# Three gathers in flight: a landing wait before each table gather of the last two stages

**Trace summary.** One profiled execution on the slowest core, in us unless ns is written; L12 is line 12 of the kernel. 1 busy time (PEld: TensorE's weight loads), 2 busy tenths in 40 slices (PEclk: granted clock), 3 DMA queues, 4 the chain that ended last, 5 costly groups with the idle time before them and its releaser, 6 DMA issues.

```text
span 2284.4 us, 31321 instructions
## 1 busy us (share of the span) xinstructions
PE 2115.3 (93%) x12505; PEld 1554.0 (68%) x12505; DVE 1309.6 (57%) x2926; ACT 638.6 (28%) x1077; POOL 897.6 (39%) x821
## 2 busy tenths in 40 slices
PE   8999989999999999889999979899889899888887
PEld 8786879898898787688888865568778555411111
DVE  4865467767446556765978887679966233300000
ACT  4335432322245233432111114451111244300000
POOL 0510000000000000010556657767667777777774
PEclk9999999999999999899999999999999999999999
DMA  5110245444321311024899999989999999999997
GB/s 197 65 38 23 108 158 189 178 184 185 111 93 56 111 56 56 5 89 148 284 362 416 416 390 370 379 351 410 415 415 416 419 418 419 418 420 419 419 419 306
DMA packets 147057, 590.03 MB, mean 258 GB/s; under 512 B 16336, under 2 KB 16464, under 8 KB 134240
## 3 DMA queue, kind: packets, MB, share of 16 engines
q0 software_dynamic: 110592, 402.70, 44.0%
q1 hardware_dynamic: 35136, 178.80, 20.7%
q10 hardware_dynamic: 1184, 6.53, 0.8%
HBM read 584.29 MB, written 3.67 MB: 257 GB/s over the span
## 4 chain that ended last, share of the span: by engine, by line
PE 28%; DVE 13%; DMA 12%; POOL 10%; issue 6%; ACT 1%; DVEq 0%; POOLq 0%; ACTq 0%
DMA big<-vtab,big 7%; POOL big L2687 6%; PE ps L1166 5%; DVE cols L1996 5%; PE ps L561 5%; PE ps L563 4%; PE ps L562 4%; PE ps L1103 3%; PE ps L1116 3%; POOL hres L2687 2%; DMA big<-utab,cols 2%; DMA B2b<-utab,cols 1%; DMA hres<-vtab,big 1%; PE ps L952 1%; PE ps L1130 1%
## 5 line engine op out<-in xcount | busy, mean ns | idle before, releaser
L1103 PE MATMUL ps<-rowb,raw 128*128 128x256 f32 x2048 | 458.3, 384 | 20.2 <-DMA raw<-ucols 15.9
L1103 PEld LDWEIGHTS ps<-rowb,raw 128*128 128x128 f32 x2048 | 388.9, 192 | 86.3 <-DMA raw<-ucols 16.2
L1166 PE MATMUL ps<-big,cols 128*32 128x512 f32 x1392 | 370.7, 619 | 32.1 <-DMA big<-vtab,big 26.1
L2687 POOL DMA_INDIRECT big<-vtab,big x348 | 338.2, 972 | 119.4 <-issue 90.0
L2611 POOL TENSOR_TENSOR small<-small,cols 128x1 f32<-128x1 f32 (+3 forms) x33 | 28.8, 876 | 892.8 <-DVE small L1612 387.2
L1166 PEld LDWEIGHTS ps<-big,cols 128*32 128x32 f32 x1392 | 66.9, 110 | 231.6 <-DMA big<-vtab,big 162.3
L2687 POOL DMA_INDIRECT big<-utab,cols x139 | 180.7, 1300 | 84.4 <-issue 36.8
L1996 DVE CUSTOM_DVE_ANT_0 cols<-big 128x1024 bf16<-128x1024 f32 x139 | 168.0, 1226 | 45.2 <-DMA big<-utab,cols 38.5
L2535 ACT ACTIVATE Aj<-ps 128x512 f32<-128x512 f32 x64 | 67.9, 1067 | 398.3 <-PE ps L1103 398.3
L561 PE MATMUL ps<-xhb,whb 128*128 128x512 f32 (+1 forms) x432 | 167.4, 387 | 5.9 <-ACT fbig L2390 3.0
L1166 PE MATMUL ps<-hres,cols 128*32 128x512 f32 x392 | 157.8, 613 | 7.4 <-DMA hres<-vtab,big 6.8
(11 more groups left out here) (390 smaller groups left out, 4456.2 us busy)
## 6 DMA issues: line engine op xcount, KB each, us to landing
raw<-ucols SPq DMA_DIRECT2D x128, 512.0 KB, 6.7
raw<-ff SPq DMA_DIRECT2D x32, 1024.0 KB, 4.9
raw<-w SPq DMA_DIRECT2D x24, 1024.0 KB, 4.9
raw<-ada SPq DMA_DIRECT2D x24, 1024.0 KB, 4.8
raw<-wo SPq DMA_DIRECT2D x8, 1024.0 KB, 4.8
raw<-wq SPq DMA_DIRECT2D x8, 1024.0 KB, 4.9
big<-vtab,big POOLq DMA_INDIRECT x348, 10.5
hres<-x SPq DMA_DIRECT2D x8, 512.0 KB, 5.2
```

The costliest lines, as they stand in the source:

```text
L1103: ins = e.matmul(PS[b][:, c:c + 256], lhsT=un[j % NU][:, k, :], rhs=h2T[k // 4][:, k % 4, :], start=(k == 0), stop=(k == 7))
L1166: ins = e.matmul(PS[hf][32 * j:32 * j + 32, :], lhsT=win[:, c0:c0 + 32], rhs=gs[i][:, hf * 512:(hf + 1) * 512], start=(m == 0), stop=(m == ...
L2687: e.indirect_dma_start(gs[i], None, utab if st == "U" else vtab, bass.IndirectOffsetOnAxis(ap=idx, axis=0)).then_inc(sems[f"l_g{i}"], 16)
```

**Starting point.**

| | before |
|---|---|
| median of 3 runs | 2287.53 us |
| the profiled execution: time, span | 2286.2 us, 2284.4 us |
| PE busy | 2115.3 us (93%) |
| DVE busy | 1309.6 us (57%) |
| GpSimd (POOL) busy | 897.6 us (39%) |
| queue of the gathers (q0) | 402.70 MB, 44.0% of 16 engines' span |
| HBM read | 584.29 MB, 257 GB/s over the span |

**Computes.**

```python
def peer(h, w_query, sub_keys, u_tab, v_tab):
    xt = h.reshape(-1, TOKEN_BLOCK, D)            # blocks of 128 tokens
    def block(xb):
        q = (xb @ w_query).reshape(TOKEN_BLOCK, P_HEADS, 2, P_HALF)
        s = jnp.einsum('thpk,hpnk->thpn', q, sub_keys).astype(jnp.float32)
        sv, si = lax.top_k(s, P_TOPK)
        ...
        eidx = jnp.take_along_axis(cidx, fpos, axis=-1)      # 8 x 16 experts of each token
        g = jax.nn.softmax(fv, axis=-1)
        u = u_tab[eidx]
        act = jax.nn.gelu(jnp.einsum('td,thkd->thk', xb, u).astype(jnp.float32), approximate=False)
        return jnp.einsum('thk,thkd->td', (g * act).astype(xb.dtype), v_tab[eidx])
    return lax.map(block, xt).reshape(Bb, S, D)
```

**Modification.** Before each gather of the stages V2 and V3, GpSimd also waits on the semaphore of the buffer into which the third gather ahead of it goes, until that one has landed. `slot_at[n]` is the buffer of gather n and `times[n]` the how-manieth use of that buffer it is; a landing adds 16 to the buffer's semaphore. Gathers of earlier stages are issued as before, and no data, buffer or order changes.

```diff
 BEHIND = 8
+AHEAD = 3
...
                 before = gather_before(st, t, k)
                 for m in (fresh[i] if before is None else (at[before],)):
                     G.wait_ge(*m)
+                if st == "V" and t >= 2:
+                    n = STAGES.index((st, t)) * NB + k - AHEAD
+                    G.wait_ge(sems[f"l_g{slot_at[n]}"], 16 * times[n])
                 e.indirect_dma_start(gs[i], None, utab if st == "U" else vtab, bass.IndirectOffsetOnAxis(ap=idx, axis=0)
                                      ).then_inc(sems[f"l_g{i}"], 16)
```

**Effect.** Run time went up by 8.0%.

The changed kernel takes 2469.48 us (median of 8 runs, 2462.89 to 2473.85) against 2285.67 us (8 runs) of the kernel before: a ratio of 1.0803, 95% interval 1.0785 to 1.082. The forecast was 2427 us. It is slower, as forecast, but by 184 us instead of 139, and outside the stated range (2390 to 2462).

A forecast was written before the change was run, and what follows sets the result against it. The prediction took table gathers to bound the last two stages, issue and DMA rate almost the same; 256 gathers, each 0.55 us later, add 141 us to 2287.5, about 2428 us. It predicted 2427 us, between 2390 and 2462.

The forecast's parts named there:

- What bounded the kernel: Last two stages: table gathers bind, one per 1.25 us, DMA engines full at 419 GB/s, about eight gathers in flight.
- The landing without a queue: Capped gathers in V2 and V3: landing takes 5.3 us, as for the kernel's first three; three share it, 1.77 us each.
- the strongest way to the other side: Gathers with two beside them land under 3.75 us, DMA engines stay full, about 2283 us; chance of the same time 0.03.
- The restart: Semaphore releasing GpSimd after a landing: some tenths of a microsecond, taking 1.77 to 1.80 us for each gather.
- The drain and the tail: Stage start: draining eight gathers to three costs about 5 us; end: last gather lands some 5 us sooner; these cancel.
- TensorE: In the last two stages, 86 to 88% busy and waiting for rows; has slack and does not become the limit.

**Why the forecast had the direction right and the size wrong.**

**The main cause.** The change caps the gathers in flight at three, and a gather's cycle, from its start to its landing (5.2 us) and on to the start of the gather that waited for it (0.76 us), is longer than three gathers take at full rate (3 x 1.245 us). The pace goes from 1.27 to 1.98 us, and 255 steps add 181 of the 184 us. With the cap alone moved, to 4, 5 and 12 in flight, the time went from 2469 us to 2382, 2318 and 2285 us, the last equal to the kernel before.

**What bounded the kernel: right.** Before, GpSimd issued a gather in 0.945 us plus 0.30 us, the DMA engines were full at 419 GB/s, and some eight gathers were in flight because a landing took 10.6 us. Most of that time was queueing: with three in flight a landing takes 5.2 us, and the 5.4 us saved for each gather buy nothing, as the time follows from how many gathers land in a stretch: 50 are issued in 100 us instead of 80.

**The landing without a queue: right.** The forecast took 5.3 us from the first three gathers of the kernel. After the change the median is 5.2 us. There is some luck in the match: the 5.3 us is the one landing of those three that the trace records, and another queue moved 1.54 MB beside their 1.57 MB. Still, what the forecast named as the strongest way to the other side, a landing under 3.75 us with two gathers beside it, did not come: the fastest landing seen with three in flight took 4.0 us.

**The restart: the step that failed.** The forecast allowed about 0.1 us between a landing and the next start (three gathers at 1.80 us against 5.3 us), though it spoke of some tenths for the semaphore. It is 0.76 us: the semaphore instruction ends 0.04 us after the landing, and the indirect DMA starts 0.72 us after that. The 0.30 us between two issues before was no measure of it, as there the wait had been met while GpSimd was still busy with the issue ahead. The cycle is therefore 5.95 us and not 5.4, and the pace 1.98 and not 1.80 us: 255 x 0.18 = 46 us more than forecast. The pace before was 1.27 us where the forecast took 1.25, which takes 5 us off again, and that leaves about 41 of the 42 us by which the forecast of 2427 us was short. The Trainium skill (DMA: Bandwidth & Descriptors, section Anatomy of one DMA — SWDGE (gpsimd) path) says that a wait happens on the issuing sequencer before dispatch; the trace agrees: the wait is recorded on GpSimd's sequencer, and the DMA starts only 0.72 us after its end. What fills the 0.72 us, no run here shows.

**The restart depends on where the wait sits.** With the two waits of each gather written in the other order, so that the landing wait belongs to the indirect DMA and not to a separate instruction ahead of it, the start came 0.26 us after the landing instead of 0.76, gathers were 1.87 us apart, and the kernel took 2438 us, 31 us less. Three were in flight in both.

**The drain and the tail: cancelled only by luck.** The forecast set about 5 us for draining the backlog against about 5 us saved at the end. The tail gave back 4.6 us. The drain cost 8.2 us, as the last gather of the stages left alone and the first that waits for a landing stand 9.47 us apart where it was 1.24. Before, and then after the change:

```profile
1934.62 0.94 POOL L2687 DMA_INDIRECT big<-vtab,big  x1 [0.31 <-issue]
1935.86 0.94 POOL L2687 DMA_INDIRECT big<-vtab,big  x1 [0.30 <-issue]
```

```profile
1929.85 0.94 POOL L2691 DMA_INDIRECT big<-vtab,big  x1 [0.30 <-issue]
1939.32 0.94 POOL L2691 DMA_INDIRECT big<-vtab,big  x1 [8.53 <-DMA big<-vtab,big]
```

The waiting stages still begin only 3.4 us later, because the last gather of the stages ahead of them, whose gathers are issued as before, started 4.8 us earlier in this execution. No run shows that to be an effect of the change: over the profiled runs of all six kernels their last gather starts between 1927.7 and 1938.2 us.

**TensorE: right, it did not set the pace.** Its granted clock fell to 0.89 and 0.94 in the capped stretches, and a matmul became longer on average. But its idle time ahead of the gathered rows in the largest buffer rose to 125.1 us, nearly all of it ended by landings. The page of the changed kernel, its line of TensorE for this buffer in all V stages (busy, mean ns, idle before and what ended it):

```profile
L1167 PE MATMUL ps<-big,cols 128*32 128x512 f32 x1392 | 413.4, 661 | 125.1 <-DMA big<-vtab,big 119.7
```

The same line of the kernel before:

```profile
L1166 PE MATMUL ps<-big,cols 128*32 128x512 f32 x1392 | 370.7, 619 | 32.1 <-DMA big<-vtab,big 26.1
```

**What the wait instruction costs when it does not block: nothing.** With the twelfth gather ahead named, all 256 waits are still there and the kernel takes 2284.93 us, a ratio of 1.0003 (0.9992 to 1.0014) to the kernel before. That matters because 1.245 + 0.74 us in series would have given the same 1.98 us.

**What to carry to other kernels.**

Before capping transfers in flight at N, compare N times the issue interval with the whole cycle: the landing without a queue, plus the restart of the engine that waits for it. Here that is 5.2 + 0.76 us against 1.245 us, so four (4.98 us) would be short even at that landing time; and since the landing grows again as the cap is raised, five still cost 1.5%. Read the restart from a place where the engine really stood waiting for a landing, not from the gap between back-to-back issues, and put the wait that will block on the transfer itself.

**What the runs showed of the hardware.**

- A GpSimd held by a separate semaphore instruction starts its indirect DMA 0.76 us after the landing waited for (0.72 us after that instruction). When the blocking wait belongs to the DMA it starts 0.26 us after the landing (same three in flight). There the separate instruction, whose own wait was met long before, is still recorded only right after the landing; that is not explained.
- The landing time of a 512 KB gather grows before the DMA engines read full: 5.2, 5.7 and 6.1 us at a cap of 3, 4 and 5, with the rate at 261, 319 and 376 GB/s. The Trainium skill (DMA: Bandwidth & Descriptors, section Anatomy of one DMA — SWDGE (gpsimd) path) fits 2.0 us plus bytes / 436e3 for a DMA issued by GpSimd, which would be an estimate of 3.2 us for 512 KB. Measured from the start of the issue, with two more in flight, it is 5.2 us, of which the issue itself is 0.94 us; the measurement decides.
- TensorE's granted clock was 0.89 where it was 67% busy in short bursts between landings, and 1.00 in the same stretch before, where it was 86% busy; 1.0 is its level of 2.4 GHz. With the two waits swapped it was 67% busy there too, at 0.95.
